# Layer 0's expert gather: down and up row as one of 8 KB, for four ranks of 32 tokens at a time

### Which function is being tuned?

```python
def one(args):                      # one block of 128 tokens
    hh, ee, gg = args               # h: 128x1024, expert numbers: 128x128, gates: 128x128
    a = jnp.einsum("tkd,td->tk", peer_down[ee], hh)
    act = gg * jax.nn.gelu(a)
    return jnp.einsum("tk,tkd->td", act, peer_up[ee])
```

### What does the change do?

In layer 0 one DMA now fetches 8 KB rows, down and up together, for 4 ranks of 32 tokens. There are five places of 1 MB (four in `rows`, one lent from `x[1]` and later from the keys' memory). Since a partition now holds a rank of a token of one quarter, `h` is repeated in PSUM by TensorE each time the quarter changes (`spread_h`, 48 times in all); gates are moved into the new order with the expert numbers. ScalarE does gelu and weights for each position by itself, in six operations of which five work on one column; VectorE keeps only the product with `h`. VectorE, ScalarE and TensorE still run the other stages between four positions and the next four. Scores of `x0` and `c0` get one more stage ahead of the gather. `x[1]` is loaded anew from `ctx` once its place has been given back.

```diff
+SPREAD_PLACES = 5
+LENT = 164
+def spread_gathers(t):
+    return [(TOP * h0 + QUADS * s + j, j, n) for n, (h0, h1) in enumerate(SETS[t]) for j in range(QUADS) for s in range(TOP * (h1 - h0) // QUADS)]
+SPREADS = [g for _ in range(2) for t in range(TT) for g in spread_gathers(t)]
+def new_quarter(n):
+    return n % P == 0 or SPREADS[n][1:] != SPREADS[n - 1][1:]
 ...
# TensorE
+            def spread_h(n):
+                run, t = GATHERS[n // P]
+                j = SPREADS[n][1]
+                pe.wait_ge(mark["h"], h_mark(run, 1, 2))
+                if n == 0:
+                    taken(pe, run, TAKEN)
+                else:
+                    pe.wait_ge(down_done, n)
+                one_of = ident[:, QUAD * j:QUAD * (j + 1)]
+                for half in range(2):
+                    for i in range(QUADS):
+                        qd = QUAD * i
+                        ins = pe.matmul(h_ps[qd:qd + QUAD, half * 512:(half + 1) * 512], one_of, h[RUNS[run][0]][:, t, half * 512:(half + 1) * 512],
+                                        start=True, stop=True, tile_position=(0, qd), skip_group_check=True)
+                ins.then_inc(h_spread, 1)
+            def spread_up(n):
 ...
+                pe.wait_ge(diag_ready, n + 1)
+                for half in range(2):
+                    qd = QUAD * ((j + 2 * half) % QUADS)
+                    ins = pe.matmul(ps[qd:qd + QUAD, UPB + half, :], quad_w[:, n % GROUP, :], spread_place(n)[:, D + half * 512:D + (half + 1) * 512],
+                                    start=(n == mine[0]), stop=(n == mine[-1]), tile_position=(0, qd), skip_group_check=True)
+                ins.then_inc(upp_done, 1)
 ...
+                    n = P * G + HALF * (2 * n0 + part_)
+                    if new_quarter(n):
+                        spread_h(n)
+                    if n and n % P == 0:
+                        spread_up(n - 1)
+                    run_stages(stages)
+                    if n % P:
+                        spread_up(n - 1)
+                    for k in range(n, n + HALF - 1):
+                        spread_up(k)
 ...
# ScalarE
+            def spread_diag(n):
+                t, col, c = n // P % TT, SPREADS[n][0], n % GROUP
+                a, sq, inner, th, weight, act_ = (v_[:, c:c + 1] for v_ in (a8, g1, g2, th8, gated8, act8))
+                act.wait_ge(down_done, n + 1)
+                act.activation(sq, a, ACT.Square, scale=GELU_A ** 0.5).then_inc(gelu_step, 1)
+                act.activation(weight, a, ACT.Copy, scale=gates_moved[t][:, col:col + 1]).then_inc(gelu_step, 1)
+                act.wait_ge(gelu_step, 5 * n + 1)
+                act.activation(inner, sq, ACT.Identity, scale=a, bias=a).then_inc(gelu_step, 1)
+                act.wait_ge(gelu_step, 5 * n + 3)
+                act.activation(th, inner, ACT.Tanh, scale=GELU_C).then_inc(gelu_step, 1)
+                act.wait_ge(gelu_step, 5 * n + 4)
+                act.activation(act_, th, ACT.Identity, scale=weight, bias=weight).then_inc(gelu_step, 1)
+                act.wait_ge(gelu_step, 5 * n + 5)
+                act.activation(quad_w[:, c, :], quad_id, ACT.Copy, scale=act_).then_inc(diag_ready, 1)
 ...
# VectorE
+            def spread_down(n):
 ...
+                c, k = n % GROUP, n % SPREAD_PLACES
+                if new_quarter(n):
+                    dve.wait_ge(h_spread, len([m for m in range(n + 1) if new_quarter(m)]))
+                dve.wait_ge(row_in[k], 16 * (n // SPREAD_PLACES + 1))
+                down = spread_place(n)[:, 0:D]
+                dve.tensor_tensor_reduce(out=down, in0=down, in1=h_ps, scale=1.0, scalar=0.0,
+                                         op0=ALU.mult, op1=ALU.add, accum_out=a8[:, c:c + 1]).then_inc(down_done, 1)
 ...
# GpSimd
-                for g in range(GROUPS):
-                    down(g)
-                    if g:
-                        up(g - 1)
 ...
+                if n >= SPREAD_PLACES:
+                    pool.wait_ge(upp_done, n - SPREAD_PLACES + 1)
+                pool.indirect_dma_start(out=spread_place(n), out_offset=None, in_=A["peer0"],
+                                        in_offset=bass.IndirectOffsetOnAxis(ap=idx_moved[t][:, col:col + 1], axis=0)).then_inc(row_in[n % SPREAD_PLACES], 16)
```

More of the change, by code:

```diff
@@ L93, in set_mark @@
     return len(SETS[0]) * t + n + 1
+def spread_gathers(t):
[3 more added lines that the diff above has]
+    return n % P == 0 or SPREADS[n][1:] != SPREADS[n - 1][1:]
 def scoring(r):
-    return [[("take", r)], [("pq", r, 0)], [("pq", r, 1)], routes(r, 0, (0, 8))[0:4], [("pq", r, 2)]]
+    first = routes(r, 0, (0, 8))
+    return [[("take", r)], [("pq", r, 0)], [("pq", r, 1)], first[0:4], [("pq", r, 2)], first[4:]]
 def spread(slots, ranks, counts):
@@ L120, in begin @@
 def begin(r, slots):
-    slots[0] += [("pq", r, 3)] + ([("moved", r, 0, 8), ("pq", r, 4)] if r == "x0" else []) + routes(r, 0, (1,))
+    slots[0] += [("pq", r, 3)] + [("pq", r, 4)] * (r == "x0") + routes(r, 0, (1,))
     slots[1] += [("pq", r, 5 if r == "x0" else 4)] + routes(r, 0, (9,))[0:2]
@@ L134, in during @@
     for t in range(TT):
[L135 to L142, removed]
+        mine = slots[t * 2 * GROUPS:(t + 1) * 2 * GROUPS]
+        for n in range(GROUPS):
+            out.append(("gather", r, t, n, mine[2 * n], mine[2 * n + 1]))
         if (r, t) == ("x1", 0):
@@ L416 @@
 ORDER = with_parts(order())
-STAGES = [st for e in ORDER for st in (e[5] + e[6] if e[0] == "gather" else [e])]
+STAGES = [st for e in ORDER for st in (e[4] + e[5] if e[0] == "gather" else [e])]
 def parted_chunks():
@@ L516, in build @@
         act8 = sb("act8", [P, GROUP])
+        gated8 = sb("gated8", [P, GROUP])
         diag = sb("diag", [P, DIAGS, P])
@@ L519, in build @@
         idx_moved = [diag[:, 4 + t, :].bitcast(u32) for t in range(TT)]
-        act_masked = sb("act_masked", [P, QUADS * GROUP])
-        act_moved = sb("act_moved", [P, GROUP])
+        gates_moved = [diag[:, 6 + t, :] for t in range(TT)]
         nmax, rsum, rinv = (sb(n, [P, 8]) for n in ("nmax", "rsum", "rinv"))
@@ L581, in gate_at @@
                 if n < 2:
-                    return h[0][:, 0, n * 512:(n + 1) * 512]
+                    return h[1][:, 0, n * 512:(n + 1) * 512]
                 if n in (2, 11):
@@ L585, in gate_at @@
                 if n < 7:
-                    return kT[:, 2 * (n - 3):2 * (n - 2), TOK:2 * TOK]
-                return vv[:, n - 5, :] if n < 9 else h[0][:, 1, (n - 9) * 512:(n - 8) * 512]
+                    return kT[:, 1, 2 * (n - 3):2 * (n - 2), :]
+                return vv[:, n - 5, :] if n < 9 else h[1][:, 1, (n - 9) * 512:(n - 8) * 512]
             if dp == 3:
@@ L655, in build @@
         chunk_in = [sem(f"chunk_in{n}") for n in range(SLOTS + ROW_SLOTS)]
-        row_in = [sem(f"row_in{n}") for n in range(GROUP)]
+        row_in = [sem(f"row_in{n}") for n in range(SPREAD_PLACES)]
         var_ready, rs_ready, half_set = sem("var_ready"), sem("rs_ready"), sem("half_set")
@@ L661, in build @@
         silu_t, silu_c = sem("silu_t"), sem("silu_c")
-        down_done, upp_done, h_copied = sem("down_done"), sem("upp_done"), sem("h_copied")
-        gelu_step, gelu_in, gelu_th, act_ready, diag_ready = (sem(n) for n in (
-            "gelu_step", "gelu_in", "gelu_th", "act_ready", "diag_ready"))
+        down_done, upp_done, h_copied, h_spread = sem("down_done"), sem("upp_done"), sem("h_copied"), sem("h_spread")
+        gelu_step, diag_ready = sem("gelu_step"), sem("diag_ready")
         both_in = [sem(f"both_in{n}") for n in range(GROUP)]
@@ L736, in pT_of, with spread_place @@
             return (pT, pT_odd)[hh % 2] if nk == 4 else pT[:, 2 * (hh % 2):2 * (hh % 2) + 2, :]
[L738 to L753, removed]
+        def spread_place(n):
+            k = n % SPREAD_PLACES
+            return both[k] if k < HALF else lent[n > LENT]
         block = ctx.enter_context(nc.Block())
@@ L1032, in att @@
                     for t in range(TT):
-                        last = pe.matmul(b[:, t * TOK:(t + 1) * TOK], qT[0:QK, i, t * P:(t + 1) * P], kT[0:QK, i, 0:TOK], start=True, stop=True)
+                        last = pe.matmul(b[:, t * TOK:(t + 1) * TOK], qT[0:QK, i, t * P:(t + 1) * P], kT[0:QK, 0, i, :], start=True, stop=True)
                     ended(last, ("s", run, i))
@@ L1037, in att @@
                         key = ("s", run, i, t)
-                        ended(pe.matmul(job(key)[:, 0:nk * P], qT[0:QK, i, t * P:(t + 1) * P], kT[0:QK, i, 0:nk * P], start=True, stop=True), key)
+                        w = nk * P // TOK
+                        ended(pe.matmul(job(key)[:, 0:nk * P].rearrange("p (w n) -> p w n", w=w), qT[0:QK, i, t * P:(t + 1) * P], kT[0:QK, 0:w, i, :],
+                                        start=True, stop=True), key)
                 if i >= 2 and i % 2:
@@ L1151, in moved @@
                 b = job(("ix", (run, t, k)))
-                for i in range(QUADS):
```

(158 more changed lines are left out.)

62 lines of the change are left out of this document (27 added, 35 removed).

### Where does the old version spend its time?

One profiled execution on the slowest core, in us unless ns is written; L12 is line 12 of the kernel. 1 busy time (PEld: TensorE's weight loads), 2 busy tenths in 40 slices (PEclk: granted clock), 3 DMA queues, 4 the chain that ended last, 5 costly groups with the idle time before them and its releaser, 6 DMA issues.

```text
span 3810.9 us, 42583 instructions
## 1 busy us (share of the span) xinstructions
PE 3046.9 (80%) x15018; PEld 1914.6 (50%) x15018; DVE 2453.2 (64%) x5511; ACT 970.1 (25%) x2143; POOL 1227.9 (32%) x1309
## 2 busy tenths in 40 slices
PE   5999776777675775676688877777798889999899
PEld 2587432233341231222255423223497779897798
DVE  3444888565569777554456887776665866565564
ACT  2332111120111111111131111112233543334433
POOL 0000566665667666666402333333100000000000
PEclk8999988889897887888899999999999989999999
DMA  7665999999999999999827999999654135454354
GB/s 295 258 238 213 385 409 397 393 388 376 386 410 390 411 404 389 409 410 410 331 72 311 391 404 409 412 414 418 261 189 161 72 138 196 168 196 166 133 177 154
DMA packets 237314, 1156.88 MB, mean 304 GB/s; under 512 B 26961, under 2 KB 27729, under 8 KB 165970
## 3 DMA queue, kind: packets, MB, share of 16 engines
q0 software_dynamic: 184320, 805.39, 52.9%
q1 hardware_dynamic: 52818, 349.25, 25.1%
HBM read 1153.49 MB, written 1.05 MB: 303 GB/s over the span
## 4 chain that ended last, share of the span: by engine, by line
PE 42%; DMA 26%; DVE 17%; POOL 7%; issue 5%; ACT 2%; SPq 0%; DVEq 0%; POOLq 0%; ACTq 0%
DMA rows<-in_peer_up,diag 13%; PE ps L1271 9%; PE ps L1273 9%; PE ps L1272 9%; POOL rows L2813 7%; DMA rows<-in_peer_down,idx 4%; DMA rows<-in_peer,idx 4%; PE ps L1209 4%; PE ps L1174 4%; DMA h_ctx<-in_peer,idx 3%; DVE rows L2323 2%; PE ps L882 1%; DVE shared L2556 1%; DVE rows L2289 1%; PE ps L1098 1%
## 5 line engine op out<-in xcount | busy, mean ns | idle before, releaser
L1209 PE MATMUL ps<-rows,diag 128*32 128x512 f32 x2048 | 587.8, 763 | 404.4 <-DMA rows<-in_peer_up,diag 396.5
L2323 DVE CUSTOM_DVE_ANT_0 rows<-rows,ps 128x1024 f32<-128x1024 f32 x512 | 615.0, 1220 | 347.5 <-DMA rows<-in_peer_down,idx 332.9
L2813 POOL DMA_INDIRECT rows<-in_peer_down,idx x512 | 486.4, 950 | 658.5 <-DVE gates L2276 370.7
L2813 POOL DMA_INDIRECT rows<-in_peer_up,diag x512 | 482.2, 942 | 251.1 <-DVE a L2323 133.0
L1209 PEld LDWEIGHTS ps<-rows,diag 128*32 128x32 f32 x2048 | 82.1, 121 | 871.6 <-DMA rows<-in_peer_up,diag 842.8
L1271 PE MATMUL ps<-hT_hi,w_hi 128*128 128x256 f32 x1792 | 506.7, 283 | 8.9 <-DVE hT_lo L2468 8.9
L1272 PE MATMUL ps<-hT_hi,w_lo 128*128 128x256 f32 x1792 | 503.5, 281 | 0.0
L1273 PE MATMUL ps<-hT_lo,w_hi 128*128 128x256 f32 x1792 | 503.4, 281 | 0.0
L2873 POOL TENSOR_TENSOR ss<-nwt,minus_half 128x1 f32<-128x1 f32 x24 | 13.2, 549 | 1091.0 <-DVE nwt L2008 1091.0
L2458 DVE TENSOR_TENSOR w_lo<-wring,w_hi 128x2048 fp32r<-128x2048 f32 x120 | 274.7, 2291 | 117.5 <-ACT w_hi L1851 116.1
L1271 PEld LDWEIGHTS ps<-hT_hi,w_hi 128*128 128x128 f32 x1792 | 340.8, 190 | 14.4 <-issue 13.4
(11 more groups left out here) (342 smaller groups left out, 4851.9 us busy)
## 6 DMA issues: line engine op xcount, KB each, us to landing
wring<-in_wgu SPq DMA_DIRECT2D x66, 1024.0 KB, 4.9
wring<-in_wdn SPq DMA_DIRECT2D x33, 1024.0 KB, 4.9
wring<-in_wG SPq DMA_DIRECT2D x32, 1024.0 KB, 8.0
wring<-in_wmod SPq DMA_DIRECT2D x29, 1024.0 KB, 8.2
wring<-in_wpq SPq DMA_DIRECT2D x24, 1024.0 KB, 8.0
rows<-in_wgu SPq DMA_DIRECT2D x22, 1024.0 KB, 4.9
rows<-in_wmod SPq DMA_DIRECT2D x19, 1024.0 KB, 7.6
rows<-in_wdn SPq DMA_DIRECT2D x11, 1024.0 KB, 4.8
```

Of the source, the lines that this page charges most:

```text
L1209: ins = pe.matmul(ps[qd:qd + QUAD, UPB + half, :], quad_w[:, j, :], rows[:, j, half * 512:(half + 1) * 512], start=(first and j < QUADS), ...
L2323: dve.tensor_tensor_reduce(out=rows[:, j, :], in0=rows[:, j, :], in1=h_ps, scale=1.0, scalar=0.0, op0=ALU.mult, op1=ALU.add, accum_out=a8[ ...
L2813: pool.indirect_dma_start(out=rows[:, j, :], out_offset=None, in_=table, in_offset=bass.IndirectOffsetOnAxis(ap=of[:, g * GROUP + j:g * GR ...
```

### How long did it take before?

| | before |
|---|---|
| median of three runs | 3817.26 us |
| the profiled execution's own time | 3812.8 us |
| its span | 3810.9 us |
| mean granted TensorE clock | 0.905 |
| TensorE matmul busy | 3046.9 us (80%) |
| VectorE busy | 2453.2 us (64%) |
| ScalarE busy | 970.1 us (25%) |
| GpSimd busy | 1227.9 us (32%) |
| data moved by DMA | 1156.88 MB, of them 805.39 MB by GpSimd's queue |

### Did it help?

Run time went up by 6.7%.

The changed kernel takes 4073.49 us (median of 9 runs, 4056.05 to 4084.66); the kernel before, run beside it, 3818.74 us. The ratio is 1.0667, with a 95% interval of 1.0649 to 1.0685, so it is some 255 us slower. The profiled execution's span is 4076.3 us, its mean granted TensorE clock 0.880.

What follows compares the result with a forecast made beforehand. The prediction took the DMA engines to bound layer 0's gathers, some 1,500 us. From 3817 us it took 40 for larger rows and added 85 for stalls, quarter changes and a later start: 3862 us, range 3745 to 3980.

Steps and rivals of the forecast that it cites:

- One to two microseconds remain, and a stage stands in the way: Layer 0's gathers: a place is taken 10.5 to 11 of 12.5 us; every fourth position another stage queues on VectorE or TensorE.
- About 0.8 us for each of 128 slots, 100 us, less where weights share the queue: Layer 0's gathers: stalls from places not yet free, about 0.8 us a slot, 100 us, less where weights share the queue.
- Larger rows should return 2.5%, about 40 us: Layer 0's gathers: 8 KB rows raise the DMA rate, as in layer 1 (412 against 402 GB/s), saving about 40 us.
- The quarter changes, 20 us more: Layer 0's gathers: VectorE waits for TensorE at quarter changes, adding 20 us.
- Six dependent ScalarE operations, 1.4 us: ScalarE's part of a place's turn: six dependent operations at about 0.2 us, so 1.4 us.
- A later start by 5 us: Start of layer 0's gathers: the first gather begins 5 us later.
- Five places suffice, 3,775 us: Layer 0 rival: stages overlap, ScalarE relieves VectorE of gelu, only DMA rate counts; about 3,775 us; faster by over 0.2%: 0.37.

### Why the prediction had the right side and less than a fifth of the size

The forecast was 3862 us, 45 us slower than before; the kernel took 4073 us, 255 us slower, outside the range that ended at 3980.

**The main cause.** Layer 0's gathers were bound by the DMA engines (share 1.00 over 1510 us). The change made one place of 1 MB wait for everything: transfer, product, ScalarE's chain, up matmuls, and whatever other stage stood in TensorE's queue before them. Before, a place got its up rows on VectorE's word alone. Call a turn the time from one issue into a place to the next issue into the same place. At 2.5 us a transfer, five such places cover a turn of 12.5 us; the shortest turn measured was 10.0 us, the mean 17.3. So the engines fell idle when a long stage came: share 0.86 over 1770 us, 248 us idle, nearly the whole loss. It was tested: a sixth place took 127 us off, against a control with the same ring for the weights; giving one place back ahead of TensorE's stage instead of behind it took 56 us off, with the same five places; both together 175 us. The 81 us that then remain are not explained by any run, and which stages hold the places, TensorE's or VectorE's, was not separated.

**"One to two microseconds remain, and a stage stands in the way": right, and the direction came from it.** The turn was forecast at 10.5 to 11 us of 12.5. The shortest of the trace is 10.0 us, so the slack was about as forecast, 2.5 us at the best. Where hardly a stage was in the way a turn took 12.5 us, with the DMA engines at their pace, and 23.1 us where spreading `h` and one projection, 8.8 us together on TensorE, lay between.

**"About 0.8 us for each of 128 slots, 100 us, less where weights share the queue": the step that failed.** It was a guess at a mean, and the discount left 60 us of it in the sum (85 less 20 and 5). It measured 248 us, 1.9 us for each slot (four positions and the stage between them and the next four). The forecast's own numbers pointed higher: 500 us of stages on TensorE are 3.9 us a slot, against 1 to 2 us of slack. But no mean would have told it well. Ten of the 128 slots hold 101 us of the idle time and 24 hold next to none. The worst loses 17.5 us with only 1.3 us of other work on TensorE: VectorE spent 10.6 us on its part of a stage before the next products, and TensorE waited 10.9 us for VectorE inside the stage after, with finished positions behind it. The forecast counted an engine's work in a stage, 5.3 us for a projection, and not its waits for other engines there.

**"Larger rows should return 2.5%, about 40 us": wrong.** This compared 402 GB/s in a stretch of layer 0 with 412 in one of layer 1. At full share the new layer 0 moves 395 GB/s and the old one moved 397. The gathers' own queue gained 1.3% (400 GB/s against 394), which the other transfers took back. What else makes the two layers differ was not tried. The Trainium skill, "DMA: Bandwidth & Descriptors", section "Measured (HBM→SBUF, 128 partitions, SWDGE, issued from GpSimd)", advises DMAs of 1 MiB or more to reach 75% or more of the peak. By that rule going from 0.5 to 1 MB should have helped; the trace does not agree, since DMAs of 0.5 MB with several under way already ran at 397 GB/s at a share of 1.00.

**"The quarter changes, 20 us more": too much, if anything.** With 44 of the 48 spreads left out the kernel was 8 us faster, within what its runs scatter.

**"Six dependent ScalarE operations, 1.4 us": 1.7 us in the chain, and no great matter.** Leaving out the gelu, which halves ScalarE's work in the stretch, gave 35 us. The length of one goes by the form: a column with fixed scale took 0.20 us, with a scale from memory 0.28, with scale and bias from memory 0.37 to 0.39. That agrees with the Trainium skill, "ScalarE: Activation LUTs", section "What ACT_TABLE_LOAD costs", which gives about 186 ns and some 93 ns for each pointer operand.

**"A later start by 5 us": near.** The first gather was issued at 378.4 us instead of 371.2, 7 us later. With the 248 us of idle time that comes to about the 255 us measured.

**"Five places suffice, 3,775 us": fell** with its first condition. VectorE did get less to do (971 us instead of 1020 in the stretch), but GpSimd's waits for a place (1226 us) all ended with TensorE's up matmuls, and in the worst slot these had stood behind a wait for VectorE.

### What carries over to other kernels?

Count places in turns, not in bytes. The old form had 4 MB and kept the DMA engines full, the new one has 5 MB and does not. The reason, read from the waits and not tested on the old form, is that the old one gave a place its up rows without waiting for TensorE. Before two transfers are joined, list what must happen until the joined place is free, add the longest stage that may stand in each in-order queue on that way, its waits for other engines included, and divide by the time of one transfer: that is the number of places wanted. Here this estimate gives eight (10 us and a stage of 9 us, by 2.5 us), and fifteen for the longest turn of 37 us, which says that such a stage should be split or moved rather than covered. No run had more than six places, so the rule itself is not shown. Where memory for one more is not to be had, moving the return of a place ahead of the long stage gives part of it for no memory (56 us here).

### What did the runs show of the hardware?

Larger gather rows bought no rate over the stretch: 8 KB rows at 395 GB/s for each full share against 397 with 4 KB rows. And over the gathers TensorE's granted clock was by and large lower where TensorE was less busy: 75% busy and 0.84 with six places and the earlier return, 71% and 0.84 before, 72% and 0.81 with the earlier return alone, 69% and 0.80 after, 67% and 0.77 with the spreads of `h` left out. The four records of one position's ups, about 1.0 us at a granted clock of 1.00 (2.4 GHz), took 1.8 to 1.9 us at 0.50 (1.2 GHz). Here is one such group in the window view of the kernel after, 1840.7 to 1842.6 us, after TensorE had waited 2.2 us for ScalarE, and one at the full clock, after a wait of 1.4 us:

```profile
1840.70:1842.60 1.90, 1.86 (x4) 0.19 (x4) 0.64 (x3) 1.19 (x5) 0.00 (x0) 0.50 1.00 418
1882.60:1883.60 1.00, 0.98 (x4) 0.14 (x4) 0.74 (x2) 0.22 (x2) 0.00 (x0) 1.00 1.02 426
```

A loop that waits thus also had slower matmuls, 0.9 us more for one position's ups at the lower clock, which lengthens the turn once more. How much of the 255 us this is was not separated.
